# Passing x a second time, by feature, and splitting it for the first projection without transposes

### What does this kernel compute?

```python
def rmsnorm(x, g):
    y = x * lax.rsqrt(jnp.mean(x * x, axis=-1, keepdims=True) + EPS)
    return y * g
for layer in range(DEPTH):
    h = rmsnorm(x, mix_norm_g[layer])
    x = x + mixer(h, cos, sin, w_in[layer], ...)   # proj = h @ w_in, then q | k | v | B | C | u
    h = rmsnorm(x, ffn_norm_g[layer])
    x = x + (swiglu(h, ...) if layer % 2 == 0 else moe_swiglu(h, ...))
return rmsnorm(x, final_norm_g)
```

### What was edited?

The host passes x once more as `in_x_by_feature`, transposed and laid out as 128 partitions x 8 blocks x 256 tokens. SyncE loads it in quarters of 256 KB, each ahead of one quarter of the q weights, into a region that is free at this time (`x_turned`); the plain x (two DMAs of 512 KB) is issued after the last q quarter instead of first. A quarter of `x_turned` and its quarter of the weights share a semaphore, except the first pair. The transposes of layer 0's first norm are gone, and ScalarE and VectorE split from SBUF. In the programs of ScalarE and VectorE, pieces 1 to 3 of q come ahead of the statistics; before, pieces 1 and 2 did.

```diff
@@ SyncE @@
-            for t in range(NT):
-                sp.dma_start(x[:, t, :], x_d[0, t * P:(t + 1) * P, :]).then_inc(x_in[t], 16)
...
                         for q in range(4):
-                            sp.dma_start(unit[buf][:, 2 * q:2 * q + 2, :], w[:, 2 * q:2 * q + 2, 0:AW])\
-                                .then_inc(q0_in[q], 16)
+                            two = slice(2 * q, 2 * q + 2)
+                            sp.dma_start(x_turned[:, two, :], xt_d[:, two, :])\
+                                .then_inc(first_turned_in if q == 0 else q0_in[q], 16)
+                            sp.dma_start(unit[buf][:, two, :], w[:, two, 0:AW]).then_inc(q0_in[q], 16)
+                        for t in range(NT):
+                            sp.dma_start(x[:, t, :], x_d[0, t * P:(t + 1) * P, :]).then_inc(x_in, 16)
@@ ScalarE @@
                             if layer == 0 and name == "q":
-                                act.wait_ge(q0_in[q], 16)
+                                act.wait_ge(q0_in[q], 16 if q == 0 else 32)
...
                     if n == 0:
-                        act.wait_ge(x_in[t], 16)
+                        act.wait_ge(x_in, 16 * NT)
...
                 for b in range(4):
-                    act.wait_ge(xT_done, 4 * n + b + 1)
+                    if n == 0:
+                        if b == 0:
+                            act.wait_ge(first_turned_in, 16)
+                        else:
+                            act.wait_ge(q0_in[b], 32)
+                        for k in (2 * b, 2 * b + 1):
+                            copy(act_hi[:, k, :], x_turned[:, k, :], scale=gain[:, k:k + 1]).then_inc(xThi_done, 1)
+                        if b == 0:
+                            mix_pieces(0, 0, 1)
+                        continue
...
                 norm_hi(2 * layer, g_mix[:, layer, :], (0, 1, 2, 3))
                 if layer == 0:
-                    pieces(1, 3)
+                    pieces(1, 4)
                 norm_stats(2 * layer, 8 * layer)
-                pieces(4 if layer else 3, 8)
+                pieces(4, 8)
@@ VectorE @@
-                    v.scalar_tensor_tensor(out=act_lo[:, k, :], in0=bank[banks[k // 2]][:, (k % 2) * 256:(k % 2) * 256 + 256],
+                    turned = x_turned[:, k, :] if n == 0 else bank[banks[k // 2]][:, (k % 2) * 256:(k % 2) * 256 + 256]
+                    v.scalar_tensor_tensor(out=act_lo[:, k, :], in0=turned,
...
                 if layer == 0:
-                    pieces(1, 3)
+                    pieces(1, 4)
@@ TensorE @@
-                if n == 0:
-                    for t in range(NT):
-                        pe.wait_ge(x_in[t], 16)
-                    for b in range(4):
-                        turned(b, 0)
-                        turned(b, 1).then_inc(xT_done, 1)
-                    return
...
-                transposed_norm(2 * layer, (0, 1, 2, 3))
-                if layer == 1:
+                else:
+                    transposed_norm(2, (0, 1, 2, 3))
                     first_piece(2, MIX_BASE[1], 4).then_inc(piece_used, 1)
```

More of the change, by code:

```diff
@@ L414, with build_trunk @@
 POOL_STEPS = 7 + NE + 5
-def build_trunk(nc, x_d, pos_d, mix_g, w_in, conv_w, sink, att_g, conv_g, w_out, ffn_g, dg, du, dd,
+def build_trunk(nc, xt_d, x_d, pos_d, mix_g, w_in, conv_w, sink, att_g, conv_g, w_out, ffn_g, dg, du, dd,
                 router, eg, eu, ed, final_g, out_d):
@@ L607, in build_trunk @@
         prob = mixbuf[:, 0:2048]
+        x_turned = mixbuf[:, 0:KT * SEQ].rearrange("p (k n) -> p k n", k=KT)
         probT = mixbuf[:, 2048:4096]
@@ L627, in build_trunk @@
         hi_done, lo_done, piece_used = sem("hi_done"), sem("lo_done"), sem("piece_used")
-        x_in = [sem("x_in0"), sem("x_in1")]
+        x_in, first_turned_in = sem("x_in"), sem("first_turned_in")
         consts_in = sem("consts_in")
@@ L988, in norm_hi @@
                 for b in range(4):
-                    act.wait_ge(xT_done, 4 * n + b + 1)
+                    if n == 0:
[8 more added lines that the diff above has]
+                        continue
+                    act.wait_ge(xT_done, 4 * (n - 1) + b + 1)
                     for k in (2 * b, 2 * b + 1):
-                        if n > 0 and b == 0:
+                        if b == 0:
                             copy(act_hi[:, k, P:SEQ], bank[banks[0]][:, k * SEQ + P:k * SEQ + SEQ],
@@ L996, in norm_hi @@
                              scale=gain[:, k:k + 1]).then_inc(xThi_done, 1)
-                    if n == 0 and b == 0:
-                        mix_pieces(0, 0, 1)
             def exps(layer, t):
@@ L2742 @@
     nc = bacc.Bacc("TRN2", target_bir_lowering=False, num_devices=1, dynamic_dma_scratch_size=2048)
-    arrays, args = {}, []
+    by_feature = np.ascontiguousarray(inputs["x"][0].T.reshape(P, KT, SEQ))
+    arrays = {"in_x_by_feature": by_feature}
+    args = [nc.dram_tensor("in_x_by_feature", by_feature.shape, F32, kind="ExternalInput").ap()]
     for name in _INS:
```

### What did one profiled run look like?

One profiled execution on the slowest core, in us unless ns is written; L12 is line 12 of the kernel. 1 busy time (PEld: TensorE's weight loads), 2 busy tenths in 40 slices (PEclk: granted clock), 3 DMA queues, 4 the chain that ended last, 5 costly groups with the idle time before them and its releaser, 6 DMA issues.

```text
span 1250.2 us, 25849 instructions
## 1 busy us (share of the span) xinstructions
PE 1226.3 (98%) x11515; PEld 852.8 (68%) x11515; DVE 598.6 (48%) x950; ACT 438.1 (35%) x662; POOL 12.7 (1%) x38
## 2 busy tenths in 40 slices
PE   7999999999998999999999999999999999999997
PEld 6878888888876777777778777734444565653454
DVE  6796555556697656664765737513111022310106
ACT  6675544446564454443754535400000000000002
POOL 3000000000000000000000000000000000000000
PEclk9999999999998999999999999999999999999999
DMA  9536844165105999999999999999999999999993
GB/s 337 154 143 256 313 159 168 64 245 158 45 1 219 421 421 424 419 422 412 420 424 418 424 423 420 423 427 425 427 427 424 427 425 425 421 424 428 423 428 149
DMA packets 92773, 419.14 MB, mean 335 GB/s; under 512 B 4792, under 2 KB 8928, under 8 KB 84464
## 3 DMA queue, kind: packets, MB, share of 16 engines
q1 hardware_dynamic: 91456, 416.30, 82.1%
q0 software_dynamic: 640, 1.12, 0.3%
q10 hardware_dynamic: 560, 0.01, 0.0%
HBM read 416.37 MB, written 1.05 MB: 334 GB/s over the span
## 4 chain that ended last, share of the span: by engine, by line
PE 93%; DMA 5%; DVE 1%; ACT 1%; issue 0%; SPq 0%; DVEq 0%; ACTq 0%
PE bank L2490 28%; PE bank L2078 15%; PE bank L2079 15%; PE bank L2080 15%; PE bank L2557 13%; DMA ring_after<-in_moe_w_down 3%; PE bank L2411 2%; DMA ring<-in_moe_w_down 1%; PE bank L2504 1%; PE bank L2144 1%; PE bank L2418 1%; PE bank L2156 1%; PE bank L2168 1%; DMA x<-in_x 0%; PE bank L2349 0%; PE bank L2419 0%
## 5 line engine op out<-in xcount | busy, mean ns | idle before, releaser
L1841 DVE TENSOR_TENSOR w_lo<-ring,w_hi 128x896 fp32r<-128x896 f32 (+2 forms) x192 | 201.9, 1088 | 80.1 <-ACT w_hi L928 75.1
L928 ACT ACTIVATE w_hi<-ring 128x896 fp32r<-128x896 f32 (+2 forms) x192 | 176.4, 949 | 111.8 <-PE bank L2080 84.9
L1205 ACT ACTIVATE silu_buf<-bank 128x448 f32<-128x448 f32 (+3 forms) x54 | 25.4, 486 | 403.5 <-PE bank L2490 403.5
L2078 PE MATMUL bank<-hi,act_hi 128*128 128x512 f32 (+1 forms) x400 | 154.4, 386 | 1.1 <-DVE lo L1351 1.1
L2080 PE MATMUL bank<-hi,act_lo 128*128 128x512 f32 (+1 forms) x400 | 152.5, 381 | 0.0
L2079 PE MATMUL bank<-lo,act_hi 128*128 128x512 f32 (+1 forms) x400 | 152.4, 381 | 0.0
L1351 DVE TENSOR_TENSOR lo<-raw_gu,hi 128x1024 fp32r<-128x1024 f32 x96 | 113.5, 1221 | 38.1 <-ACT hi L928 38.0
L1864 DVE TENSOR_TENSOR silu_buf<-silu_buf,bank 128x448 f32<-128x448 f32 (+3 forms) x54 | 28.7, 549 | 188.1 <-PE bank L2490 166.8
L2490 PE MATMUL bank<-ring,late_acts 128*32 128x448 f32 x1200 | 115.0, 539 | 0.0
L928 ACT ACTIVATE hi<-raw_gu 128x1024 fp32r<-128x1024 f32 x96 | 97.2, 1061 | 37.2 <-PE bank L2080 33.3
L2490 PE MATMUL bank<-ring,first_acts 128*32 128x224 f32 x2048 | 103.8, 354 | 0.6 <-ACT silu_buf L1205 0.6
(11 more groups left out here) (279 smaller groups left out, 1492.3 us busy)
## 6 DMA issues: line engine op xcount, KB each, us to landing
ring<-in_moe_w_down SPq DMA_DIRECT2D x58, 1792.0 KB, 20.3
ring<-in_moe_w_gate SPq DMA_DIRECT2D x57, 1792.0 KB, 19.9
ring<-in_moe_w_up SPq DMA_DIRECT2D x55, 1792.0 KB, 20.8
ring_after<-in_moe_w_up SPq DMA_DIRECT2D x9, 1792.0 KB, 22.8
raw_gu<-in_w_in SPq DMA_DIRECT2D x7, 2048.0 KB, 12.4
ring_after<-in_moe_w_down SPq DMA_DIRECT2D x6, 1792.0 KB, 21.3
ring_after<-in_moe_w_gate SPq DMA_DIRECT2D x6, 1792.0 KB, 21.1
raw_gu<-in_dense_w_gate SPq DMA_DIRECT2D x5, 2048.0 KB, 7.8
```

Source lines behind the costliest of these rows:

```text
L928: return nc.scalar.activation(out, in_, ACT.Copy, **kw)
L1205: nc.scalar.activation(out, gate, ACT.Silu).then_inc(e_silu_done, 1)
L1841: v.tensor_tensor(w_lo[:, n % WP, 0:b - a], flat(u)[:, a:b], w_hi[:, n % WP, 0:b - a], ALU.subtract).then_inc(w_lo_done, 1)
L2078: mm(out, ah, wh, start=start, stop=False, **kw)
```

### How long did it take before?

| what | value |
|---|---|
| median of 3 runs | 1253.61 us (1253.15 to 1254.1) |
| span of the profiled execution, first to last instruction | 1250.2 us |
| TensorE matmuls busy | 1226.3 us, 98% of the span |
| VectorE busy | 598.6 us, 48% |
| ScalarE busy | 438.1 us, 35% |
| chain that ended last, TensorE's share | 93% |
| chain that ended last, DMA's share | 5% |
| mean granted TensorE clock | 0.996 |

### Did it help?

Run time stayed within half a per cent, up by 0.37%.

The changed kernel is slower: 1258.91 us median of five runs (1256.95 to 1259.28) against 1253.61 us (1253.15 to 1254.91) for the kernel before. The medians lie 5.3 us apart; the ratio over all runs, 1.0037 (95% interval 1.0025 to 1.0049), makes it 4.6 us (3.1 to 6.1). The two profiled executions differ by 5.4 us: their spans are 1250.2 us before and 1255.6 us after. Both are quick ones of their kernels: 1250.2 us is shorter than the spans of all 37 executions of the kernel before that were timed beside the experiments (1250.3 to 1253.4), and 1255.6 us is the second shortest of five (1255.2 to 1257.5).

A forecast was written before the change was run, and what follows sets the result against it. TensorE's start on q piece 1 was taken to bound the kernel: 16.3 us instead of 14.22, 2.1 us later, made 1255.7 us, and a few tenths for DMA issues 1255.9. Range 1253.5 to 1258.2, 8 times in 10.

The forecast's parts named there:

- The pace is set by piece 1, and a shift of it goes through to the end: TensorE, q weights: its start on piece 1 (14.22 us before) decides; no idle time worth naming follows for tens of microseconds.
- The first piece starts near 8 us, which only lengthens the pause behind it: TensorE, q piece 0: first weight quarter lands some 2.5 us earlier, so piece 0 starts near 8 us, without gain.
- The high part of piece 1 waits for the last q quarter, and 3.2 us later piece 1 starts: ScalarE, after that landing: two splits of x 0.8 us, high part 1.03, low part 1.2, hand-over 0.2; start at 16.3 us.
- That quarter lands near 13.1 us: Load of the last q weight quarter: the same 3 MB stands ahead as before, so it lands no earlier than 13.1 us.
- The upper end of the range leaves room for TensorE resuming slowly: TensorE after a pause of several microseconds: slow resumption allowed for only in the range's upper end, 1258.2 us.
- The two tenths that the forecast added for more DMA issues: Issuing of more DMAs: a few tenths of a microsecond, raising the sum from 1255.7 to 1255.9 us.
- The extra 1 MB costs nothing more: c weights delayed from 21.6 to about 24.3 us; low part ready near 26.6, TensorE wants it near 27.4: no cost.
- The way to no loss: Last q quarter and its x land two microseconds sooner in smaller pieces; piece 1 starts near 14.2, time stays 1253.6 us.

### Why was the prediction right in kind and too small in size?

The forecast was 1255.9 us, slower by 2.3, within 1253.5 to 1258.2; measured were 1258.91 us, slower by 5.3 and above that range.

**The main cause.** (The weights are multiplied unit by unit, q, then kv, c, u; q in four pieces, 0 to 3.) The changed kernel is slower because ScalarE splits the q weight pieces 1 to 3 only after all four quarters of x, and the split of the last quarter of x waits for the last quarter of the weights. That lands at 14.98 us. TensorE, done with piece 0 at 14.76, waits 3.41 us, starts piece 1 at 18.16 instead of 14.22, and then runs most of its products at 1.2 GHz. By the start of kv it is 5.41 us behind (28.07 against 22.66), and the whole span is 5.4 us longer. Behind this stands a second wait that would cost as much by itself: the plain x, now queued between q and kv, brings the c weights from 21.56 to 27.87 us. With the order of the splits mended alone, the kernel took 1257.58 us; with the plain x moved behind u alone, 1257.88; with both, 1252.94, against 1253.19 before (where x is moved, the first norm's statistics are taken from other values at the same cost). Either wait hides the other, so neither mend shows any gain without the other.

**The pace is set by piece 1, and a shift of it goes through to the end.** Right: 5.41 us at the start of kv are 5.41 us at 385 us and 5.4 us in the span.

**The first piece starts near 8 us, which only lengthens the pause behind it.** Right in that it gains nothing, too early by 1.3 us: the first weight quarter landed 1.4 us sooner, not 2.5 (6.86 against 8.29), and piece 0 started at 9.30 instead of 10.74. Nor did the early start lengthen the pause: the products of piece 0 ran at 0.43 us instead of 0.23, and it ended 1.0 us later than before (14.76 against 13.75).

**The high part of piece 1 waits for the last q quarter, and 3.2 us later piece 1 starts.** Right in mechanism and in this length: 3.18 us from landing to start (14.98 to 18.16).

**That quarter lands near 13.1 us.** This step failed: the term was mis-sized by 1.9 us, for the quarter landed at 14.98. The number came from one trace. Over eight traces the last of the load's sixteen parts landed between 13.10 and 15.14 us, in a second trace of the kernel before at 14.36, while the first parts agreed within 0.7 us. So more than half of the 1.9 us is, as far as eight traces tell, the spread of the slowest part from run to run. The quarter was also issued later (4.66 instead of 3.44 us, with the turned quarters issued in between); the three traces with the loads of before have the last part at 13.9 us in the mean, the five with turned quarters at 14.6, so some 0.7 us may be the change's own. The kernel before was hardly exposed to the spread, because its piece 1 needs the second quarter, while the change made piece 1 wait for the fourth. A landing that was harmless has become the critical one, and its latest values count, not one reading.

**The upper end of the range leaves room for TensorE resuming slowly.** This was the second failure: it should have been a term of the sum. Piece 1 took 4.45 us instead of 2.86, with the granted clock at 0.50, which is 1.6 us. That the pause brings it was shown by filling the pause: with fourteen matmuls behind piece 0 whose result nobody reads (on the kernel with x behind u), the clock stayed at 1.00, piece 1 took 2.72 us instead of 5.28, and the time fell from 1257.88 to 1256.04 us, the kernel before at 1253.19 and 1253.52 beside them.

With both terms the sum comes out: of the 3.94 us by which piece 1 starts later, the forecast had 2.1 and the landing brings 1.9, less 0.05 that the steps between took less; with 1.59 for the slow products, less 0.12 that the later q pieces took less, that is the 5.41 us at the start of kv. The two tenths that the forecast added for more DMA issues showed as no term of their own.

**The extra 1 MB costs nothing more.** True of the changed kernel, where c did not wait, since TensorE was late itself: the banks for c were free at 33.1 us, and TensorE came to c at 33.8. But the reasons were wrong. c landed at 27.87, not 24.3. TensorE was due at c at 28.41 before the change, which with the forecast's 2.1 us makes 30.5, not the 27.4 of the forecast. And c waits for more than its low part: its banks are freed by copies that stand behind four splits on ScalarE, 5.3 us after the landing (26.99 to 32.26 in the run with the order mended). The extra load given to the kernel before, used by nobody, cost 2.3 us (1255.46 against 1253.19).

**The way to no loss**, a last quarter landing two microseconds sooner, did not occur in any of the traces.

What stays open is why the last part of such a load comes so much later in some traces than in others. It also makes up most of c's delay beyond the forecast: with 1 MB put ahead of it, the first part of c landed 2.0 to 2.6 us later (22.60 to 23.08 us against 20.53 and 20.56 in the two traces of before), close to the 2.8 us per MB that were expected, but its last part 3.2 to 6.3 us later (25.81 to 27.87 against 21.56 and 22.57).

### What carries over to other kernels?

Loads cut into pieces and interleaved help only if the engine that takes them up works in the same order; an engine that runs its program in sequence holds every early piece back until the latest one that its program asks for first. Before bytes are put ahead of others in a queue, find every later user of that queue and the slack that it has, and test two suspects together as well as singly: here each mend alone gave nothing, and only both together gave the time back. Price a pause of TensorE at its length plus the slow products after it, and take landing times from several traces when a wait is moved onto the last part of a load.

### What did the runs show of the hardware that was not expected?

- The granted clock fell after short waits of TensorE: in the last 0.1 us of a wait of 2.31 us, within one of 4.18 us, and 0.4 us after one of 3.41 us had ended, with the products already running again. It did not fall after the wait of 1.84 us, nor where fourteen matmuls filled the gap. Each fall cost 1.6 to 2.6 us.
- The clock column read 1.00 for the very first matmuls of the changed kernel, though they followed each other at 0.43 us, the pace that the same trace has at 0.50. The trace's first clock record begins only at 15.15 us there; ahead of it the spacing tells the pace, not the column. In two traces of the unchanged kernel piece 0 ran once at 0.23 us and once mostly at 0.43, after the same transposes.
- One load of 512 KB landed with its sixteen parts 1.1 to 2.8 us apart, and the first part hardly moved.
- Near 390 us, in a stretch in which TensorE is idle about half of the time, the granted clock falls to 0.50 in every trace, whatever the kernel, but not for equally long: for 6.8 us in five traces (both of the kernel before among them) and for 10.2 us in three (the run with both edits, the one with 1 MB more to load, the one with the pause filled). Between 385 and 405 us these three lost 0.7 to 1.0 us against the first trace of the kernel before, the other four less than 0.1. That is a part of the spread of about 2 us between runs of one kernel; what decides the length no run here shows.
